# A two-layer streaming encoder on eight cores: prompt and sample on separate cores, adaLN without GpSimd, unsplit column products

**Profiler page.** The page is one execution under the profiler, slowest core; times in us unless marked ns, Lnnn a source line. Parts: engine busy times, 40 slices in busy tenths (PEclk is TensorE's granted clock), DMA queues, the critical chain, the costliest instruction groups (busy, mean ns, idle before and its releaser), DMA issues.

```text
span 1115.0 us, 16645 instructions; the slowest of 8 cores (1097.8 to 1115.0 us)
## 1 busy us (share of the span) xinstructions
PE 924.8 (83%) x4894; PEld 699.9 (63%) x4894; DVE 840.2 (75%) x920; ACT 586.2 (53%) x881; POOL 409.7 (37%) x296
## 2 busy tenths in 40 slices
PE   4679899889699788989883996779677796999995
PEld 0122269778698688978862875635455664677664
DVE  2386966797867879779679789596877776888786
ACT  3374564555545545454344266254335374777774
POOL 2000004655444636465367479474446200000000
PEclk9889999999889979999995586679898897999998
DMA  8989964757556447666565484553455689899993
GB/s 253 343 268 285 320 212 152 253 194 257 187 186 242 163 159 245 208 231 221 172 192 157 145 284 154 185 160 123 131 183 173 206 277 282 274 328 337 330 333 133
DMA packets 68356, 249.17 MB, mean 223 GB/s; under 512 B 8383, under 2 KB 8448, under 8 KB 67375
## 3 DMA queue, kind: packets, MB, share of 16 engines
q1 hardware_dynamic: 66620, 242.46, 65.7%
q0 software_dynamic: 1648, 5.65, 1.9%
HBM read 245.74 MB, written 2.34 MB: 222 GB/s over the span
## 4 chain that ended last, share of the span: by engine, by line
PE 39%; DVE 25%; DMA 14%; issue 13%; ACT 6%; DVEq 1%; SPq 1%; POOL 0%; ACTq 0%; POOLq 0%
PE banks L818 38%; DMA w_raw<-in_weights 14%; DVE acc L1401 11%; DVE w_lo L1387 5%; ACT w_hi L1165 3%; ACT w_scaled L1150 1%; DVE acc L1398 1%; DVE h_lo L1467 1%; DVE st L1533 1%; DVE pd L1547 0%; SPq L739 0%; DVE xT L1459 0%; DVE ckv_p L1496 0%; DVE st L1536 0%; PE banks L830 0%
## 5 line engine op out<-in xcount | busy, mean ns | idle before, releaser
L1387 DVE TENSOR_TENSOR w_lo<-w_raw,w_hi 128x1024 fp32r<-128x1024 f32 x273 | 359.2, 1339 | 155.5 <-ACT w_hi L1165 153.7
L765 POOL TENSOR_TENSOR acc<-acc,w_scaled 128x512 f32<-128x512 f32 x240 | 377.4, 1572 | 238.4 <-ACT w_scaled L1150 210.8
L1165 ACT ACTIVATE w_hi<-w_raw 128x1024 fp32r<-128x1024 f32 x273 | 283.8, 1054 | 181.9 <-DMA w_raw<-in_weights 131.5
L1401 DVE SCALAR_TENSOR_TENSOR acc<-w_raw,cond,acc 128x512 f32<-128x512 f32 x240 | 297.3, 1239 | 19.7 <-DVE mod L1411 1.5
L1150 ACT ACTIVATE w_scaled<-w_raw,cond 128x512 f32<-128x512 f32 x256 | 169.4, 714 | 84.7 <-DMA w_raw<-in_weights 56.3
L818 PE MATMUL banks<-h_hi,w_hi 128*128 128x272 f32 (+1 forms) x672 | 148.7, 304 | 29.7 <-DVE w_lo L1387 29.7
L818 PE MATMUL banks<-h_lo,w_hi 128*128 128x272 f32 (+1 forms) x672 | 145.1, 299 | 0.0
L818 PE MATMUL banks<-h_hi,w_lo 128*128 128x272 f32 (+1 forms) x672 | 144.1, 297 | 0.0
L818 PEld LDWEIGHTS banks<-h_hi,w_hi 128*128 128x128 f32 (+1 forms) x672 | 111.5, 198 | 40.3 <-issue 39.0
L818 PEld LDWEIGHTS banks<-h_lo,w_hi 128*128 128x128 f32 (+1 forms) x672 | 111.6, 198 | 0.0
L818 PEld LDWEIGHTS banks<-h_hi,w_lo 128*128 128x128 f32 (+1 forms) x672 | 110.3, 196 | 0.0
(11 more groups left out here) (291 smaller groups left out, 1193.1 us busy)
## 6 DMA issues: line engine op xcount, KB each, us to landing
w_raw<-in_weights SPq DMA_DIRECT2D x452, 512.0 KB, 5.6
xT<-in_xT SPq DMA_DIRECT2D x4, 1088.0 KB, 15.5
x<-in_x_rows POOLq DMA_DIRECT2D x1, 896.0 KB, 8.2
scale_b<-in_scale_pool POOLq DMA_DIRECT2D x1, 896.0 KB, 13.7
gfin_b<-in_gfin POOLq DMA_DIRECT2D x1, 896.0 KB, 11.3
out_y<-x SPq DMA_DIRECT2D x4, 224.0 KB, 2.5
out_k<-kT POOLq DMA_DIRECT2D x8, 56.0 KB, 2.3
out_v<-v_p POOLq DMA_DIRECT2D x1, 320.0 KB, 3.3
```

The lines of the kernel that those rows point to most:

```text
L765: pool.tensor_tensor(into, into, w, ALU.add).then_inc(ada_summed[1], 1)
L1165: act.activation(hi[:, w.high], raw[:, w.slot], ACT.Copy).then_inc(w_upper, 1)
L1387: dve.tensor_tensor(lo[:, w.slot], raw[:, w.slot], hi[:, w.high].bitcast(F32), ALU.subtract).then_inc(w_lower, 1)
L1401: dve.scalar_tensor_tensor(out=into, in0=w, scalar=cond[:, k, 0:1], in1=into, op0=ALU.mult, op1=ALU.add).then_inc(ada_summed[0], 1)
```

**Old kernel.**

| | us |
|---|---|
| median of 3 runs | 1122.31 (1122.0 to 1124.12) |
| span of the profiled execution (core 1, the slowest) | 1115.0 |
| PE busy | 924.8 (83%) |
| VectorE (DVE) busy | 840.2 (75%) |
| ScalarE (ACT) busy | 586.2 (53%) |
| GpSimd (POOL) busy | 409.7 (37%) |
| read from HBM | 245.74 MB, 222 GB/s over the span |

**Task.**

```python
def _trunk(x, c, ...):
    cond = silu(c)
    for i in range(2):
        shift, scale, gate = split(cond @ w_ada[i] + b_ada[i], 3)      # 2048 x 6144, each layer
        h = rmsnorm(x, g_norm[i]) * (1 + scale) + shift
        y = attn_mixer(h) if i == 0 else pool_mixer(h)
        x = x + gate * y
    return rmsnorm(x, g_final)

def attn_mixer(h):                                                     # D = 2048
    qa, ka, va, cq, ckv, kpe, gate = split(h @ w_in)                   # 2048 x 6208
    # A: 8 heads, two softmaxes of 64 dims each, p0 - lam * p1, values of 128, RMSNorm
    # B: 8 heads over a 512-d latent ckv and a 64-d rotary key
    # a query reads each key whose chunk of 64 is not later than its own
    return (concat(o_a, o_b) * silu(gate)) @ w_out                     # 2048 x 2048

def pool_mixer(h):
    u, gate = split(h @ w_in, 2)                                       # 2048 x 4096
    d = trailing_mean(u, window 2 / 4 / 8 / 16 by channel group) - u
    m = grouped(d, w_grp) * scale                                      # 4 of 512 x 512
    return (m * silu(gate)) @ w_out                                    # 2048 x 2048

y_prompt, ... = _trunk(x_prompt, c_prompt, ...)     # 512 rows, no cache
y_sample, ... = _trunk(x_sample, c_sample, ...)     # 32 rows, 512 cached rows before them
```

**Modification.** One core (the eighth) computes the sample's rows, seven compute the prompt's, 74 rows each. Every core works on 512 rows of keys (R) plus 32 slots for given ones; the sample's cached keys, values and latents are loaded into the same tiles and added to (zeros on the prompt cores). A core has M = 89 output rows and one conditioning vector. The sample's own softmax steps, its tiles kc, vc, cc, kp and their products are gone.

```diff
-OWN = NP // CORES
-HALO = 16
-NQ = HALO + OWN
-M = NS + NQ
-R = NS + NP
-HALF = R // 2
+PROMPT_CORES = CORES - 1
+OWN = -(-NP // PROMPT_CORES)
+HALO = 15
+M = HALO + OWN
+R = 512
+EXTRA = 32
+NK = R + EXTRA
+HALF = NK // 2
...
-SLOTS = 8
-MORE_SLOTS = 4
+SLOTS = 13
...
-SPLIT_KINDS = ("ada", "K", "V", "C", "P", "q", "cq", "gate", "out", "u", "pg", "grp", "pout")
+SPLIT_KINDS = ("K", "V", "C", "P", "q", "cq", "gate")
...
+COLUMN_KINDS = ("out", "u", "pg", "grp", "pout")
+COLUMN_BANKS = {"out": (2, 3, 6), "u": (0, 1, 5), "pg": (2, 3, 6), "grp": (0, 1, 5), "pout": (2, 3, 6)}
+STAGGER = {"out": 3, "u": 3, "pg": 3, "grp": 4, "pout": 3}
```

```diff
                 if s.kind == "ada":
...
                     for kk in range(2):
+                        for half in range(2):
+                            tile = slice(TW * (2 * kk + half), TW * (2 * kk + half + 1))
+                            m = mm(PS[tile, s.bank, 0:AW], cond32[:, 2 * s.part + kk, :],
+                                   wr[:, kk * COL + half * AW:kk * COL + (half + 1) * AW], s.first, s.last)
...
+                if s.kind == "vada":
                     dve.wait_ge(raw_in[s.slot], 16 * (s.turn + 1))
...
                     for kk in range(2):
...
+                            dve.scalar_tensor_tensor(out=acc, in0=w, scalar=cond[:, k:k + 1], in1=acc, op0=ALU.mult, op1=ALU.add
+                                                     ).then_inc(vada_sum, 1)
```

```diff
-                        for n, (w, h) in enumerate(((wh, h_hi), (wh, h_lo), (wl, h_hi))):
-                            for a in range(2):
-                                m = mm(PS[0:width, b + a, 0:HALF], w[:, ws], h[:, k, a * HALF:(a + 1) * HALF],
-                                       k == 0 and n == 0, k == KT - 1 and n == 2)
+                        for e in range(UNIT // (n_k * width)):
+                            at = kk * (UNIT // n_k) + e * width
+                            for n, (w, h) in enumerate(((wh, h_hi), (wh, h_lo), (wl, h_hi))):
+                                m = mm(PS[0:width, s.bank + e, :], w[:, at:at + width], h[:, k, :], k == 0 and n == 0, k == KT - 1 and n == 2)
```

```diff
+        n_k = PARTS[kind] // 2
+        even = n_k - STAGGER[kind]
+        own = [(k, c) for k in range(even) for c in range(3)] + [(k, c) for c in range(3) for k in range(even, n_k)]
+        fourth = [(k, b) for k in range(n_k) for b in range(BLOCKS)]
...
+                elif s.kind == "round":
...
+                    tasks = [(3, s.fourth[0], s.fourth[1], BLOCKS, s.fourth[1])]
+                    tasks += [(s.own[1], s.own[0], b, b, s.own[1]) for b in range(BLOCKS)]
+                    for chunk, k, b, tile, bank in tasks:
...
+                        dst = PS[TW * tile:TW * tile + rows.stop - rows.start, COLUMN_BANKS[s.what][bank], :]
+                        m = mm(dst, by_rows[s.what][:, at, rows], raw[:, t.slot, chunk % 2 * COL:(chunk % 2 + 1) * COL], k == 0, k == n_k - 1)
```

More of the change, by code:

```diff
@@ L106, in __init__ @@
         self.steps, self.units, self.expand, self.turn, self.soft = [], [], {}, {}, []
+        self.column_unit, self.column_done, self.bank_turns = {}, {}, {}
 class Next:
     def __init__(self):
-        self.unit, self.split, self.row, self.ada, self.stage, self.scored = 0, 0, 0, 0, 0, 0
-        self.wide, self.taken, self.done, self.turns, self.by_row, self.attention = 0, 0, 0, 0, 0, False
+        self.unit, self.split, self.row, self.ada, self.vada, self.vdone, self.stage = 0, 0, 0, 0, 0, 0, 0
+        self.wide, self.done, self.turns, self.by_row, self.attention = 0, 0, 0, 0, False
+        self.row_banks = ROW_BANKS[1:]
         self.lane = {4: 0, 7: 0}
-        self.slots, self.slots_from = list(range(SLOTS)), 0
-        self.slot_turns, self.slot_last = [0] * (SLOTS + MORE_SLOTS), [None] * (SLOTS + MORE_SLOTS)
+        self.row_turns = {b: 0 for b in ROW_BANKS}
+        self.slot_turns, self.slot_last = [0] * SLOTS, [None] * SLOTS
 def build_schedule():
@@ L130, in add, with next_row, unit @@
         return s
[L132 to L136, removed]
+    def next_row(kind):
+        bank = n.row_banks[n.row % len(n.row_banks)]
+        n.row += 1
+        n.row_turns[bank] += 1
+        return bank, n.row_turns[bank] - 1
+    def unit(kind, chunk, part=0):
+        split = kind in SPLIT_KINDS
+        slot = n.unit % SLOTS
         s = add(kind, chunk=chunk, part=part, unit=n.unit, slot=slot, turn=n.slot_turns[slot],
@@ L178, in lane, with row, round_ @@
         return s
+    def row(kind, **kw):
+        s = add(kind, **kw)
+        s.bank, s.row_turn = next_row(kind)
+        return s
     def chunk_units(kind, chunk):
         return [lambda p=p: unit(kind, chunk, p) for p in range(PARTS[kind])]
+    def round_(kind, k, c, fourth_k, fourth_b):
+        for key in ((kind, k, c // 2), (kind, fourth_k, 1)):
+            if key not in found.column_unit:
+                part = len([u for u in found.column_unit if u[0] == kind])
+                s = unit(kind, key[2], part)
+                s.k = key[1]
+                found.column_unit[key] = s
+        n.done += 1
+        s = add("round", what=kind)
+        s.own, s.fourth = (k, c), (fourth_k, fourth_b)
+        s.first = kind not in found.bank_turns
+        if s.first:
+            found.bank_turns[kind] = {b: n.row_turns[b] for b in COLUMN_BANKS[kind] if b in ROW_BANKS}
+        n_k = PARTS[kind] // 2
+        if c == 1:
+            found.column_unit[kind, k, 0].done = n.done
+        if c == 2:
+            found.column_unit[kind, k, 1].done = n.done
+        if k == n_k - 1:
+            found.column_done[kind, c] = n.done
+        if (fourth_k, fourth_b) == (n_k - 1, BLOCKS - 1):
+            found.column_done[kind, 3] = n.done
@@ L183, in expand, with rounds @@
+    def rounds(kind):
+        n_k = PARTS[kind] // 2
+        even = n_k - STAGGER[kind]
+        own = [(k, c) for k in range(even) for c in range(3)] + [(k, c) for c in range(3) for k in range(even, n_k)]
+        fourth = [(k, b) for k in range(n_k) for b in range(BLOCKS)]
+        return [lambda o=o, f=f: round_(kind, *o, *f) for o, f in zip(own, fourth)]
     def expand(a):
-        kind = "modT" if a in SHIFT0 or a in SCALE0 else "modA"
-        nth = len(found.expand)
+        made = [u for u in steps if u.kind in ("ada", "vada") and u.chunk == a and u.last][0]
+        nth = made.nth
@@ L209, in build_schedule, with take @@
-    early = {(3, 3): ("K", 0), (3, 6): ("K", 1)}
-    for j, a in enumerate(SHIFT0):
+        s.what = made.kind
+        found.expand[made.kind, nth] = s
+        return s
+    def take(items, count):
+        for _ in range(count):
+            if items:
+                items.pop()()
+    late = [*SHIFT1, *SCALE1, *GATE0, *GATE1]
+    chunks = [chunk_units("ada", a) for a in late[:FIRST]]
+    by_vector = []
+    for n_a, a in enumerate(late[FIRST:]):
+        items = chunk_units("vada", a)
+        items[5:5] = [lambda n_a=n_a: expand(late[n_a + FIRST - 1])]
+        by_vector += items
@@ L211, in build_schedule @@
+    by_vector.reverse()
+    for j in range(4):
+        for p in range(8):
+            unit("ada", SCALE0[j], p)
+            if j == 0:
+                add("square", k=2 * p)
+                add("square", k=2 * p + 1)
+            if j and p == 2:
+                expand(SHIFT0[j - 1])
+                add("h", j=j - 1)
+        if j == 0:
+            add("rstd")
         for p in range(8):
-            unit("ada", a, p, plain=p % PLAIN_SHIFT == PLAIN_SHIFT - 1)
+            unit("ada", SHIFT0[j], p)
@@ L213, in build_schedule @@
             if p == 2:
[L214 to L220, removed]
+                expand(SCALE0[j])
+                add("h_scale", j=j)
+            if j and p in (1, 4, 7):
+                unit("K", p // 3, j - 1)
+    for n_c in range(FIRST):
+        for n_g, go in enumerate(chunks[n_c]):
+            go()
+            if n_c == 0 and n_g == 2:
+                expand(SHIFT0[3])
+                add("h", j=3)
@@ L223, in turn_later @@
+    for i in range(3):
+        unit("K", i, 3)
+    if FIRST == 2:
+        expand(late[0])
+    n.row, n.row_banks = 0, ROW_BANKS
     def turn_later(kind, chunk):
@@ L227, in turn_later @@
         return go
[L229 to L234, removed]
+    light, turns = [], []
     for kind, j in [("q", 0), ("q", 1), ("cq", 0)] + [("gate", j) for j in range(4)]:
[L236 to L240, removed]
+        light += chunk_units(kind, j)
+        turns.append((len(light), kind, j))
+    for at, kind, j in turns[::-1]:
+        light.insert(min(at + (5 if kind == "cq" else 3), len(light)), turn_later(kind, j))
     light.reverse()
[L242 to L261, removed]
+    unit("K", 3, 0)
+    wide = [("K", 3)] + [("C", i) for i in range(LT // 2)] + [("V", i) for i in range(HEADS // 2)] + [("P", 0)]
+    heavy = [(kind, i, p) for kind, i in wide for p in range(PARTS[kind])][1:]
+    light_even, ada_even = len(light) / (len(heavy) - 1), VADA_EARLY * len(by_vector) / (len(heavy) - 1)
```

(87 more changed lines are left out.)

1460 lines of the change are left out of this document (608 added, 852 removed).

**Effect.** Change in run time: -18.6%.

The changed kernel takes 913.9 us (912.5 to 915.39) against 1122.6 us (1122.0 to 1124.12) in four runs each: ratio 0.8141, 95% interval 0.8123 to 0.8158, 209 us less. The profiled execution spans 910.9 us on core 7; the cores lie between 901.6 and 910.9 us.

The account below looks back on a forecast made before the run. Before the change no one engine set the pace, except the DMA at the end; 740 us of DMA was the floor. AdaLN 155, projections about 275, attention about 185 and end about 230 us sum to 845 us, range 780 to 930.

Parts of the forecast that it names:

- Direction and range: Whole kernel: 845 us forecast, 780 to 930; chances faster 0.94, same 0.01, slower 0.05.
- No one engine sets the pace: Kernel before, 150 to 400 us: PE busy 218 of 250 us, VectorE 187, DMA engines at 0.60; 0.48 from 680 to 840.
- The wide products: PE's k-tiles: three 512-column products replace six of 272, 0.22 us each; at most about 0.65 us saved on each of 336.
- VectorE's relief: VectorE splits 97 weight tiles instead of 273, saving 176 x 1.34 = 236 us.
- The add's relief: VectorE's 240 adaLN adds stay, at 1.24 us before and less once GpSimd no longer adds beside them; no saving given.
- The four column tiles of a round together: Unsplit column products: if a round's four tiles run together, 204 rounds take 180 to 216 us.
- The strongest way to slower: A round's four tiles run one after another: 865 us in the end stage alone, kernel about 1,450 us; slower 0.05.
- The DMA as the limit of the end: End stage: before at DMA share 1.00 and 334 GB/s; DMA stays the limit, 136 tiles, 71 MB, 215 us.
- The floor of 740 us: Whole kernel: 439 weight tiles, about 245 MB, at 334 GB/s take at least 740 us.
- By stages: AdaLN and early K tiles 155 us, projections 410 to about 275, attention 280 to about 185, end 275 to about 230.

**Why the prediction was right in direction and range, and 69 us too low.**

The main cause of the gain is that GpSimd and ScalarE no longer take part in adaLN for a second conditioning vector, so that VectorE is faster. With that work alone left out of the kernel before, it took 1030.6 us (ratio 0.9204, 89 us of the 209 us less). With GpSimd's adds alone put back into the changed kernel (and 12 slots for 13) it took 1027.8 us, 117 us more. Adds of GpSimd on a buffer that nothing waits for still cost 68 us, together with that one slot, whose own price no run shows. The mechanism is that VectorE's add and split are slower beside GpSimd: 1239 and 1339 ns in the kernel before, 749 and 1222 ns there without the second vector's work. The loads wait for VectorE to be done with a tile, 472 us in all in the kernel before. They waited for GpSimd itself only 37 us there, and 4 us with the adds put back into the changed kernel. ScalarE's own share was not measured.

The second cause is the number of slots: with 8 for 13 the changed kernel took 999.2 us, 86 us more, with the DMA share in the projections back from 0.91 to 0.71. Of these, 51 us fell in the projections and 9 us in adaLN, where the kernel before had 8 slots too; 21 us fell in the end stage, where it had 12 but for the output projection. The cause overlaps with the first, as both starve the loads; the sum of what was undone part by part is larger than the gain. The first K tiles placed among the adaLN tiles gave 16 us. Of the 97 us that the attention became shorter, 51 us came when the second vector's work was left out of the kernel before. The other 46 us are not explained by a run: 16 softmax steps for 22, 89 output rows for 112 and the unsplit products of out were not run alone.

On the chip's side: "the Trainium skill", page "SBUF — State Buffer", section "Summary: rules for kernel authors", says that where VectorE has two inputs in SBUF and GpSimd reads SBUF too, the one issued second waits for the other's end. The trace agrees in kind: VectorE's add had a median of 1567 ns in the kernel before, beside GpSimd, and 751 ns in the changed kernel, without it.

Point by point:

- Direction and range. Faster was right, and 913.9 us lies between 780 and 930 us, near its upper end. 845 us was 69 us too low. That it fell inside the range is in part luck: with 8 slots the changed kernel took 999 us, outside it, and the forecast had no term for the slots.
- "No one engine sets the pace" before. Right for PE: halving its wide products gave only 21 us, since PE then waited 78.6 us for w_lo instead of 29.7 us. The second vector's work, which slows VectorE, had the larger part, 89 us.
- The wide products, priced at 0.22 us for one of 272 columns, at most 0.65 us saved in a k-tile, some 220 us of PE in all. This step failed. The price was the busy time of a group divided by its count, but products in flight overlap those of other groups: the three groups of wide products sum to 438 us, while PE was busy for 386 us in that whole stretch, other products included. By the starts, two of 272 take 0.25 us and one of 512 takes 0.23 us. The saving is 20 us of PE work, and with the changed kernel's products split in two again it took 914.1 and 916.6 us for 913.9 us.
- VectorE's relief: 97 tiles to split for 273, forecast as 236 us less, came to 243 us (359 to 116 us). The add's relief, once GpSimd no longer adds beside VectorE, was named and not priced, though it belongs to the largest part: the adds fell by 240 x 0.49 = 117 us and the splits by 31 us when the second vector's work alone was left out, and the kernel by 89 us.
- The slots, 8 to 13, had no term at all, and cost 86 us when undone, some 60 us of it in stages where the change had raised them from 8.
- The four column tiles of a round together, forecast at 0.88 to 1.06 us: right, 0.862 us a round (29 rounds in 25 us). A plain fp32 product of 512 columns, on 4 stationary columns, took 0.86 us by itself in the kernel before, so four now run in the time of one. The strongest way to slower, the four one after another, did not come; by the forecast's own stages it would have been 155 + 275 + 185 + 865 = 1,480 us and not 1,450.
- The DMA as the limit of the end: right as a rate, 334 GB/s before and 332 GB/s after. But PE stood close behind it: with about half of the bytes to load (38 MB for 74) the stage took 228 us for 242 to 246 on the same cores. The forecast of 230 us for 71 MB missed the start and the tail of the stage, whose DMA share was 0.92 at 298 GB/s.
- The floor of 740 us took 334 GB/s for all stages. Queues were busy for 86.6% of 910.9 us, 789 us, as adaLN ran at 296 to 315 GB/s with the share at 0.96 to 0.98. This counts the DMA's time and does not explain the whole miss: with 37% fewer bytes of weights, cores at the same granted clock took only 31 us less.
- By stages: 155, 275, 185 and 230 us were forecast, 165, 301, 198 and 247 us came. All were short, none by more than 10%. The forecast cut the kernel before at other places, 150, 410, 280 and 275 us, so its savings are the better test. It gave 135 us to the projections (115 came), 95 us to the attention (97 came) and 45 us to the end, which lost only 3 us: there is most of the miss, as far as stages with different cuts can be compared. In the projections PE alone was busy for 277 us, more than the 275 us that the whole stage was given. The sum came near though its largest price on PE was wrong by a factor of ten, since the stage lengths had been taken from the DMA and from PE's total work after the change (0.22 us for each 512-column product, which holds).

**What to carry to other kernels.**

Before an idle engine is given work that a busy one could do later, look at what it does to its neighbour: the same VectorE instruction took 1239 ns beside GpSimd's adds and 749 ns without them, and everything that waits for VectorE is late with it. Price a matmul by the distance between starts in the timeline, not by the group's busy time over its count. When a kernel streams weights and the DMA share stands at 0.6 to 0.7 with no engine full, try more slots early: 8 to 13 was worth 86 us in the changed kernel. What they would have given in the kernel before was not run.

**What the runs showed of the hardware.**

- An fp32 product leaves two records; four of 32 stationary columns by 512 columns, on the four column groups, take 0.862 us together at full clock, and one alone, of 4 stationary columns, takes 0.86 us. "The Trainium skill", page "TensorE: Matmul & The Clock Gate", section "Measured speedup vs the span model", gives 2.38 times for three column tiles; the four tiles here come to 4.0 times by these two figures.
- Products of 256 and of 272 columns with a new 128 x 128 stationary tile each start 0.12 and 0.125 us apart: a weight load of about 190 ns by its record (medians 192 and 188 ns) does not show in the pace.
- With half of the wide products left out of the kernel before, the mean granted clock in the projections was 0.82 for 0.94, so part of the work saved was given back as slower work. With the second vector's work left out too it was 0.86, where the second vector's work left out alone gave 0.95.
- GpSimd slows VectorE also where the two touch no common tile: add 1066 ns for 750, split 1530 ns for 1222. Where GpSimd reads the tile that VectorE reads, it is 1199 and 1678 ns.
